# Prompt attention over input rows: probabilities applied before the value weights, and low split parts written in place

## The chip, the cores and the metric

The kernel runs on the 8 NeuronCores of one Trainium2 chip, as one program with different data per core. The metric is the device time of the slowest core, in microseconds. The time before is 1288.79 us, the median of 3 runs (1288.59 to 1331.54). The engines are called PE (TensorE, matmuls), PEld (its weight loads), DVE (VectorE), ACT (ScalarE), POOL (GpSimd) and SP (SyncE, which issues most weight transfers).

## The reference, cut to what matters

Two decoder layers run over a prompt of 16 + 256 rows and over 8 sample sequences of 8 rows. Layer 0 mixes tokens by differential attention, layer 1 by causal pooling; each is followed by a gated MLP (D_MODEL 2048, D_FF 5632). What the change touches is layer 0's attention:

```
u = rmsnorm(h, mix_norm)
q, k, v = split(u @ w_qkv)            # 8 heads, two 128-wide sub-heads each for q and k, v 256 wide
p = softmax(q k^T / sqrt(128) - slope * dist)
a = p[sub 0] - lam * p[sub 1]
o = sum over segments of a @ v        # the sample rows also attend to 2048 cached rows (16 pages of 128)
h += (rmsnorm(o) * 0.8) @ w_o
```

The new keys and values of all rows are outputs too.

## The kernel before, in words

Each core has one sample sequence (8 rows) and 32 own prompt rows. For them it needs 48 prompt rows as queries (32 own, 15 before them for the pooling layer, one more): R0 = 56 query rows. Keys and values are needed for all KEYS = 280 rows (8 + 272), and each core computes them for itself.

All weights stream from HBM in units of 128 x 2048 fp32 (1 MB) through a ring of raw buffers, in the order of `STREAM`: 16 units for the queries, with the first 8 of 16 key units between them; the other 8 key units, each with two pages of cached keys; 16 value units, with 16 pages of cached values among them; 16 units of the output projection wo; then the MLPs and the pooling weights. SP issues the weights, POOL the pages (gathered by an indirect DMA). Six buffers serve up to the value stage; six more (`MORE_FROM`) join as attention's tiles come free, so 12 serve the MLPs.

Every matmul on weights is done in two parts. ACT copies half a unit (1024 columns) to a rounded high part (L778, `split_hi`), DVE subtracts it from the raw data to give the low part (L963, `split_lo`), both into one of four `parts` buffers. PE then multiplies by both. A raw buffer is refilled once its low part is written (`wait_slot`, L664 and L650). ACT may write half n only when PE has used half n - 4 (`half_used`). PE, ACT, DVE and POOL each walk the same written lists of steps, `walk_queries`, `walk_keys`, `walk_values`, then `walk("wo")` and so on; every engine takes its share of a step when its turn comes, in order. `ahead` puts the split of the unit two places further on behind each step.

In the value stage (`walk_values`) a value unit is 128 output features: PE keeps weights as the stationary operand and streams all 280 normalised rows by it (L1347), high weights by high and low rows, low weights by high rows, 48 matmuls a unit. ACT evicts the transposed values (L872). Per head PE turns them to rows (`value_turn`, L1464 and L1469), and multiplies by the head's turned probabilities (`prompt_values`, L1479). Between the halves of the projection stand the steps of the prompt's softmax (`prompt_score` L1448, `prompt_weights` L1131, `prompt_turn` L1456), the sample's softmax (`new_score`, `probs_turn` L1402) and its 16 value pages (`page_half` L1422: the page's high and low parts, 512 columns a matmul), folded at the end (`past_out` L1432). `head_norm` normalises the heads in two groups, 12 and 4 chunks, and wo follows, its matmuls and those of the queries and MLPs at L1290 and their folds at L1302.

Of the kernel before, what the change touches and what calls it, by code (L numbers as in the profile page):

```python
# [15 lines left out]
F32 = mybir.dt.float32  # L16
# [36 lines left out]
TAILK = KEYS - 2 * P  # L53
EXT = STATE + NT
# [5 lines left out]
RAW, MORE = 6, 6  # L60
# [8 lines left out]
U_WO = U_KV + 2 * DC  # L69
# [7 lines left out]
PAGES_AFTER = [0] * 2 + [2] * (NPAGE + 4 - DC) + [1] * (2 * DC - 8 - NPAGE) + [0] * 2  # L77

KEYS_BEHIND = {U_Q + j: i for i, j in enumerate(range(QU // 2, QU))}
EARLY = len(KEYS_BEHIND)  # L80
KEY_PAGES = [0] * EARLY + [2] * (NPAGE + EARLY - DC) + [1] * (2 * (DC - EARLY) - NPAGE)
STREAM = []
# [5 lines left out]
for _i in range(DC):  # L88
    STREAM += [("w", U_KV + DC + _i)]
    STREAM += [("p", NPAGE + sum(PAGES_AFTER[:_i]) + _j) for _j in range(PAGES_AFTER[_i])]  # L90
STREAM += [("w", u) for u in range(U_WO, U_END)]
assert len(PAGES_AFTER) == len(KEY_PAGES) == DC and sum(PAGES_AFTER) == sum(KEY_PAGES) == NPAGE

KEY_SLOTS, PROB_SLOTS, QUERY_SLOTS, VALUE_SLOT = [RAW, RAW + 1], [RAW + 2], [RAW + 3], RAW + MORE - 1
MORE_FROM = {("w", U_KV + DC + 3): KEY_SLOTS, ("w", U_WO + 4): PROB_SLOTS, ("w", U_WO + 6): QUERY_SLOTS,
             ("w", U_WO + RAW + 4): list(range(RAW + 4, RAW + MORE))}

SPLITS = [item for item in STREAM if item[0] == "w" or item[1] >= NPAGE]
# [3 lines left out]
def _plan_slots():  # L102
# [3 lines left out]
    for item in STREAM:  # L106
        turns = MORE_FROM.get(item, []) + turns
        at = turns.pop(0)
        turns.append(at)
        key = (item[0], at)  # L110
# [80 lines left out]
def walk_queries():  # L191
# [4 lines left out]
    for what, n in walk("q"):  # L196
# [6 lines left out]
        if key is not None and not (what == "unit" and n[2] == BLOCKS[n[0]][-1][0]):  # L203
# [3 lines left out]
            yield "kv_out", key  # L207
            key = None
# [24 lines left out]
def walk_values():  # L233

    page = 0
    for v in range(DC):
        i, h = DC + v, v // 2
        unit = ("w", U_KV + i)
        if v == 0:
            yield "score", NPAGE - 1  # L240
        elif v % 2 == 0:
            yield "value_turn", h - 1
        if v == DC - 1:
            yield "head_norm", 0
        yield "half", (i, 0)
        if v == 0:
            yield "new_score", 0
        yield from ahead(unit, 0)
        if v % 2 == 0:
            yield "prompt_score", h  # L250
        if v == 0:
            yield "probs_weights", 0
        if v == 1:
            yield "probs_turn", 0
        if v == 2:
            yield "prompt_turn", 0
        if v == DC - 1:
            yield "prompt_turn", h
        yield "half", (i, 1)
        if v == DC - 1:  # L260
            yield "head_split", 0
        yield "kv_out", i
        if v % 2 and 1 < v < DC - 1:
            yield "prompt_turn", h
        if v == DC - 2:
            yield "past_out", 0
        if v < DC - 1:
            yield from ahead(unit, 1)
        if v % 2 == 0:
            yield "prompt_weights", h  # L270
        if v == 1:
            yield "probs_turn", 1
            yield "probs_turn", 2
        for _ in range(PAGES_AFTER[v]):
            for k in range(2):
                yield "page_half", (page, k)
                yield from ahead(("p", NPAGE + page), k)
            page += 1
        if v == DC - 3:
            yield "past_rows", 0  # L280
        if v % 2 == 0 and v:
            yield "prompt_values", h - 1
    yield "value_turn", H - 1
    yield from ahead(("w", U_WO - 1), 1)
    yield "prompt_values", H - 1
    yield "head_norm", 1
    yield "head_split", 1
# [4 lines left out]
TURN = {}  # L292


def _plan_banks():
    count = [0] * 8

    def turn(use, bank):
        TURN[use] = (bank, count[bank])
        count[bank] += 1  # L300

# [1270 lines left out]
```

## Time and profile before

| | |
|---|---|
| median of 3 runs | 1288.79 us (1288.59 to 1331.54) |
| profiled execution | 1293.91 us, slowest core 1292.1 us (core 2), fastest 1282.2 |
| granted clock of the cores | 0.955 to 0.966 |
| busy on core 2 | PE 1091.0 us (84%), DVE 944.6 (73%), ACT 813.7 (63%), POOL 121.8 (9%) |
| moved | 387.29 MB, mean 300 GB/s |
| low parts L963 | 696, mean 1254 ns |
| high parts L778 | 696, mean 1051 ns |
| value stage | 228 to 412 us; first wo matmul at 412.54 |
| evictions of 512 columns | ACT 590 ns (L812), DVE 687 ns (L1097) |
| one prompt turn, one prompt score on PE | 0.73 us, 0.69 us |

The span is the time from the first to the last instruction of a core; the slices of the page are 32.3 us each. A matmul's own duration (about 400 ns for 512 columns) contains its way through the array; what a group costs PE is the distance from its start to the next group's start, and the rows below that come from the timeline and from the chain of waits are read in that way. In these rows a plain fp32 matmul is recorded as two instructions, one on rounded parts as one. The clock column is the share of full speed that TensorE was granted.

### The profile page before, as it was taken

To read this page: it belongs to the slowest core of one execution; us is meant where nothing else is said; L and a number is where in the kernel's file an instruction comes from. 1 tells how busy PE (TensorE), PEld (TensorE's weight loads), DVE (VectorE), ACT (ScalarE), POOL (GpSimd) and SP (SyncE) were. 2 spreads that over 40 slices of the span, in tenths; PEclk is the share of its full clock that TensorE was granted. 3 is DMA by queue.
4 is the path that set the end of the run, shared out by engine and by line. 5 is a ranking of instruction groups with operands and counts; after the bars stand their busy time and mean duration, and the time that the engine had idled before them with its cause. 6 is when DMAs were issued, how large, how long until landed. Compare 5 with 4: busy or idle time off the path is not lost.

```text
span 1292.1 us, 18728 instructions; the slowest of 8 cores (1282.2 to 1292.1 us)
## 1 busy us (share of the span) xinstructions
PE 1091.0 (84%) x5868; PEld 761.6 (59%) x5868; DVE 944.6 (73%) x1005; ACT 813.7 (63%) x987; POOL 121.8 (9%) x108
## 2 busy tenths in 40 slices
PE   6699999999998979997877777758999877777776
PEld 5499999888997655554544544436454433443333
DVE  6965555465555989998787778775999877777776
ACT  5555343455453768887776766644888866776664
POOL 0601110211000110000000000012000000000000
PEclk9699999999997989999999999976999999999999
DMA  9778886877656999999999999997999999999994
GB/s 281 261 251 238 267 264 221 275 236 254 207 170 205 331 339 335 337 336 340 340 338 339 334 344 339 335 343 255 327 343 342 333 340 339 337 339 338 341 336 161
DMA packets 53854, 387.29 MB, mean 300 GB/s; under 512 B 6160, under 2 KB 6176, under 8 KB 7168
## 3 DMA queue, kind: packets, MB, share of 16 engines
q1 hardware_dynamic: 48672, 351.20, 81.4%
q0 software_dynamic: 4944, 34.85, 8.6%
q8 instruction: 51, 0.84, 0.3%
q14 instruction: 43, 0.35, 0.1%
q10 hardware_dynamic: 144, 0.05, 0.0%
HBM read 384.59 MB, written 1.49 MB: 299 GB/s over the span
## 4 chain that ended last, share of the span: by engine, by line
PE 39%; DMA 34%; DVE 11%; ACT 6%; issue 6%; SPq 3%; POOL 0%; ACTq 0%; DVEq 0%; POOLq 0%
DMA raw<-wdn 15%; DMA raw<-wgu 15%; PE ps L1347 15%; PE ps L1290 13%; DVE parts L963 8%; ACT parts L778 5%; SPq L678 3%; DMA raw<-wpool 3%; PE ps L1383 2%; PE ps L1422 2%; PE ps L1362 1%; PE ps L1302 1%; PE ps L1479 1%; PE ps L1268 1%; PE ps L1325 1%
## 5 line engine op out<-in xcount | busy, mean ns | idle before, releaser
L963 DVE TENSOR_TENSOR parts<-raw,parts 128x1024 fp32r<-128x1024 f32 x696 | 840.4, 1254 | 256.3 <-ACT parts L778 254.6
L778 ACT ACTIVATE parts<-raw 128x1024 fp32r<-128x1024 f32 x696 | 698.1, 1051 | 271.9 <-PE ps L1347 83.5
L1290 PE MATMUL ps<-parts,xs 128*112 128x512 f32 (+1 forms) x1696 | 483.3, 418 | 112.7 <-DVE parts L963 93.2
L1290 PEld LDWEIGHTS ps<-parts,xs 128*112 128x112 f32 (+1 forms) x1696 | 261.6, 170 | 318.6 <-issue 248.3
L1290 PE MATMUL ps<-parts,hid 128*112 128x512 f32 (+1 forms) x704 | 199.3, 410 | 62.5 <-DVE parts L963 62.0
L1347 PE MATMUL ps<-xhi,parts 128*128 128x280 f32 x1024 | 214.8, 298 | 0.0
L1290 PEld LDWEIGHTS ps<-parts,hid 128*112 128x112 f32 (+1 forms) x704 | 102.6, 164 | 155.8 <-issue 129.0
L1347 PEld LDWEIGHTS ps<-xhi,parts 128*128 128x128 f32 x1024 | 167.1, 189 | 4.6 <-issue 3.4
L1347 PE MATMUL ps<-xlo,parts 128*128 128x280 f32 x512 | 149.7, 292 | 0.0
L1347 PEld LDWEIGHTS ps<-xlo,parts 128*128 128x128 f32 x512 | 97.0, 189 | 0.6 <-issue 0.2
L743 POOL TENSOR_TENSOR hid<-hid,hid 128x224 fp32r<-128x224 f32 (+1 forms) x22 | 25.8, 1175 | 492.1 <-ACT hid L935 492.1
L1302 PEld LDWEIGHTS ps<-cst,rows 112*128 112x128 f32 (+1 forms) x512 | 65.1, 196 | 8.5 <-issue 4.6
L1302 PE MATMUL ps<-cst,rows 112*128 112x56 f32 (+1 forms) x512 | 63.4, 277 | 3.0 <-ACT rows L812 2.9
L812 ACT ACTIVATE rows<-ps 112x512 f32<-112x512 f32 (+1 forms) x60 | 35.4, 590 | 47.7 <-PE ps L1290 47.5
L732 POOL TENSOR_TENSOR sq<-h 128x224 f32<-128x224 f32 (+1 forms) x16 | 15.5, 966 | 317.5 <-DVE h L1017 298.3
L863 ACT ACTIVATE keyT<-ps 128x512 f32<-128x512 f32 x32 | 19.0, 593 | 37.2 <-PE ps L1383 37.2
L1383 PE MATMUL ps<-cst,raw 128*128 128x128 f32 x256 | 34.1, 276 | 0.0
L1422 PE MATMUL ps<-parts,probsT 128*128 128x512 f32 x128 | 33.2, 402 | 0.4 <-DVE parts L963 0.2
L1383 PEld LDWEIGHTS ps<-cst,raw 128*128 128x128 f32 x256 | 28.5, 141 | 3.0 <-issue 3.0
L713 POOL DMA_INDIRECT raw<-cache_k,rows_of_page x16 | 16.3, 1017 | 124.8 <-PE ps L1383 64.0
L1422 PEld LDWEIGHTS ps<-parts,probsT 128*128 128x128 f32 x128 | 22.9, 188 | 6.7 <-issue 1.9
L713 POOL DMA_INDIRECT raw<-cache_v,rows_of_page x16 | 18.4, 1148 | 86.5 <-DVE parts L963 85.3
(140 smaller groups left out, 433.8 us busy)
## 6 DMA issues: line engine op xcount, KB each, us to landing
raw<-wgu SPq DMA_DIRECT2D x176, 1024.0 KB, 27.3
raw<-wdn SPq DMA_DIRECT2D x88, 1024.0 KB, 33.5
raw<-wkv SPq DMA_DIRECT2D x32, 1024.0 KB, 7.0
raw<-wq SPq DMA_DIRECT2D x16, 1024.0 KB, 10.2
raw<-wo SPq DMA_DIRECT2D x16, 1024.0 KB, 8.2
raw<-wpool SPq DMA_DIRECT2D x4, 1024.0 KB, 33.0
x_rows<-x SPq DMA_DIRECT2D x4, 560.0 KB, 7.4
k<-k_own POOLq DMA_DIRECT2D x1, 448.0 KB, 6.4
```

What stands on the lines that cost most here:

```text
L678: sp.dma_start(raw[slot][:, :], weight(u)).then_inc(raw_full[slot], 16)
L713: pool.indirect_dma_start(out=raw[slot][:, :], out_offset=None, in_=cache[g // NPAGE], in_offset=bass.IndirectOffsetOnAxis(ap=rows_of_page ...
L743: pool.tensor_tensor(hids[layer][:, at, r:2 * r], hid[:, 0:KG * r].rearrange("p (c t) -> p c t", c=KG), hids[layer][:, at, 0:r].bitcast(F3 ...
L778: act.activation(parts[(n - 1) % SPLIT][:, 0, :], raw[slot][:, HALF * k:HALF * k + HALF], ACT.Copy)\
L812: act.activation(rows[n % 4][0:r, :], ps[block_bank(n)[0]][0:r, :], ACT.Copy).then_inc(y_out, 1)
L863: act.activation(keyT[i % 2][:, BW * g:BW * g + BW], src[:, :], ACT.Copy).then_inc(done, 1)
L963: dve.tensor_tensor(lo, raw[slot][:, HALF * k:HALF * k + HALF], hi.bitcast(F32), ALU.subtract)\
L1290: mm = pe.matmul(ps[bank][0:2 * r, :], stationary[:, c0 + c, :], parts[n % SPLIT][:, part, at:at + BW], start=(k == 0 and c == 0 and part ...
L1302: mm = pe.matmul(out[:, at:at + r], rows[y % 4][0:2 * r, P * c:P * c + P], folds[l][0:2 * r, :], start=True, stop=True)
L1347: mm = pe.matmul(ps[b][:, 0:KEYS], w, rhs[:, c, :], start=(c == 0 and n == 0), stop=(c == DC - 1 and n == 2))
L1383: mm = pe.transpose(out[:, P * e:P * e + P], src[:, at:at + P], ident)
L1422: mm = pe.matmul(ps[2 + 2 * k + c][:, :], probsT[:, page, :], parts[(h - 1) % SPLIT][:, part, BW * c:BW * c + BW], start=(page == 0 and pa ...
```

## The change

The value weights are no longer applied to all 280 rows. By linearity, a head's output is (a x u) Wv, so the probabilities a (turned, with each row's norm rate folded in, as high and low parts pT0, pT1, pT2) are first applied to the raw input rows, which are loaded a second time with rows on the partitions (`x_units`, two units of 1 MB, and `x_last`, 96 rows of 2048 that POOL splits into `x_tail`). That is `x_half`: for each of the 16 feature chunks seven matmuls of 384 to 448 columns (8 heads by 48 or 56 rows) into banks 0 and 1, evicted by ACT and DVE as high and low parts to `mixed`, with the norm gain. Then `v_half` keeps the 112 columns (high and low) of the own rows `xq`, and of the head's mixed rows, as stationary operand and streams 256-wide value weights by them: 16 matmuls of 256 columns a half, 512 in all. `v_out` evicts and `v_fold` folds both, the own values for the output and the head's result.

`value_turn`, `prompt_values`, the evictions of vT and the copies of v_own go. The order changes: after the keys come all scores and the 16 value pages, with the prompt's softmax between their halves, the two x steps after pages 9 and 13, and only then the 16 value units. The last `v_fold` and the second `head_norm` move among the first units of wo (`walk_out`).

The low part is written over the raw data (`low`, an alias of the raw buffers), and `highs` holds four high halves alone. A buffer is refilled once PE has used both halves (`half_used`), not when it is split. The ring begins with 7 buffers instead of 6; six more join (13 instead of 12), the first two at the seventh value unit, two at wo 8, one at wo 10, one at wo 12. The tiles keyT, qT and others have moved.

```diff
-RAW, MORE = 6, 6
+RAW, MORE = 7, 6
+for _i in range(NPAGE):
+    STREAM += [("p", NPAGE + _i)]
+    STREAM += [("x", X_BEHIND[_i])] if _i in X_BEHIND else []
+STREAM += [("w", U_V + u) for u in range(DC)]
+MORE_FROM = {("w", U_V + 6): [PROB_SLOT, TURN_SLOT], ("w", U_WO + 8): FOLDED_SLOTS, ("w", U_WO + 10): [VALUE_SLOT],
+             ("w", U_WO + 12): [OWN_SLOT]}
...
 def walk_values():
+    yield "score", NPAGE - 1
+    yield "new_score", 0
+    for h in range(3):
+        yield "prompt_score", h
+    yield "probs_weights", 0
+    yield "probs_turn", 0
+    yield "probs_turn", 1
+    yield "prompt_score", 3
+    yield "probs_turn", 2
+    for page in range(NPAGE):
+        for k in range(2):
+            yield "page_half", (page, k)
+            yield from ahead(("p", NPAGE + page), k)
+            if k == 0 and page < H:
+                yield "prompt_weights", page
+                yield "prompt_turn", page
+            if k == 1 and page + 4 < H:
+                yield "prompt_score", page + 4
+        if page in X_BEHIND:
+            for k in range(2):
+                yield "x_half", (X_BEHIND[page], k)
+                yield from ahead(("x", X_BEHIND[page]), k)
+    yield "past_rows", 0
     for v in range(DC):
+        h = v // 2
+        yield "v_half", (v, 0)
+        yield from ahead(("w", U_V + v), 0)
         if v == 0:
+            yield "past_out", 0
         elif v % 2 == 0:
+            yield "v_fold", h - 1
+        if v == DC - 3:
             yield "head_norm", 0
+        yield "v_half", (v, 1)
+        yield from ahead(("w", U_V + v), 1)
+        if v % 2:
+            yield "v_out", h
...
+def walk_out():
+    rest = {0: [("v_fold", H - 1), ("head_square", 1)], 1: [("head_norm", 1)], 2: [("head_split", 1)]}
...
-            if kind == "w" or at >= NPAGE:
-                engine.wait_ge(lo_done, halves_n((kind, at), 1))
+            if kind != "p" or at >= NPAGE:
+                engine.wait_ge(half_used, halves_n((kind, at), 1))
...
+                if g == NPAGE + 12:
+                    pool.wait_ge(tail_full, 16)
+                    pool.tensor_copy(x_tail[0:TAILS, :], tail_in[0:TAILS, :]).then_inc(tail_hi, 1)
+                    pool.wait_ge(tail_hi, 1)
+                    pool.tensor_tensor(x_tail[0:32, :], tail_in[0:32, :], x_tail[0:32, :].bitcast(F32),
+                                       ALU.subtract).then_inc(tail_ready, 1)
...
+                elif what == "prompt_score":
+                    act.wait_ge(p_max, n + 1)
+                    act.activation(ps_p[n % 4][:, 0:KEYS], ps_p[n % 4][:, 0:KEYS], ACT.Exp, bias=p_neg_max[n % 4],
+                                   accum_out=p_total[n % 4]).then_inc(p_exp, 1)
...
-                    hi, lo = (parts[(n - 1) % SPLIT][:, e, :] for e in range(2))
+                    hi, lo = highs[(n - 1) % SPLIT][:, :], lows(slot, HALF * k, HALF * k + HALF)
...
+                elif what == "x_half":
+                    for j in range(KG):
+                        c = 8 * u + KG * k + j
+                        out, done = take(("px", c))
+                        out = out[:, 0:H * R0].rearrange("p (h t) -> p h t", h=H)
+                        for t, probs, first in ((0, pT0, 0), (1, pT1, NT)):
...
+                            for m, (w, part) in enumerate(((hi, 0), (hi, 1), (lo, 0))):
+                                mm = pe.matmul(out[:, :, first:R0], w, probs[:, part, :, :],
+                                               start=(t == 0 and m == 0), stop=False)
...
+                elif what == "v_half":
+                    for c in range(first, first + KG):
...
+                        for bank, tokens in ((own, xq[:, c, :]), (both, mixed[:, c, h, :])):
+                            for part, w in enumerate(parts):
+                                mm = pe.matmul(ps[bank][0:2 * R0, 0:VD], tokens, w, start=(c == 0 and part == 0),
+                                               stop=(c == DC - 1 and part == 1))
```

## Rows read from the trace of the kernel before

**Rows 1.** The page, the span in 40 slices of 32.3 us: PE clock and GB/s.
```profile
PEclk9699999999997989999999999976999999999999
GB/s 281 261 251 238 267 264 221 275 236 254 207 170 205 331 339 335 337 336 340 340 338 339 334 344 339 335 343 255 327 343 342 333 340 339 337 339 338 341 336 161
```

**Rows 2.** Windows: stretch, busy per engine (instructions), then PE clock, DMA share, GB/s.
```profile
core 2: us, PE busy (x) PEld busy (x) DVE busy (x) ACT busy (x) POOL busy (x), PEclk, DMA share, GB/s
30.90:48.00 17.10, 10.18 (x24) 6.62 (x25) 16.43 (x11) 7.01 (x8) 9.73 (x4) 0.52 0.86 287
54.80:68.50 13.70, 10.33 (x27) 6.98 (x28) 13.60 (x8) 6.99 (x8) 5.82 (x2) 0.52 0.62 215
68.50:129.00 60.50, 60.50 (x429) 57.36 (x428) 34.90 (x29) 32.14 (x40) 5.03 (x4) 1.00 0.81 248
129.00:228.40 99.40, 99.40 (x1184) 93.70 (x1182) 51.37 (x83) 38.77 (x59) 12.18 (x13) 1.00 0.78 245
228.40:412.50 184.10, 178.07 (x1230) 160.97 (x1227) 101.28 (x137) 92.39 (x156) 20.89 (x19) 0.96 0.71 224
430.00:860.00 430.00, 351.43 (x1432) 218.19 (x1430) 349.33 (x319) 307.12 (x343) 29.56 (x28) 0.98 1.00 338
```

**Rows 3.** Chain that ended last, 225 to 470 us: start, us, what.
```profile
239.81 1.73 PE ps L1402 x16
...
269.13 4.12 PE ps L1422 x16
...
347.82 1.65 PE ps L1479 x12
349.47 6.38 PE ps L1347 x48
...
386.36 4.40 PE ps L1432 x32
```

**Rows 4.** Timeline of SP's queue, 225 to 460 us: start, us, transfers issued.
```profile
348.92 74.08 SPq L678 DMA_DIRECT2D raw<-wo  x16
424.95 33.02 SPq L678 DMA_DIRECT2D raw<-wgu  x13
```

**Rows 5.** Timeline of PE: a value turn, and two folds of wo.
```profile
273.09 0.60 PE L1464 MATMUL ps<-cst,vT 128*128 128x128 f32 x4
...
437.40 0.99 PE L1302 MATMUL ps<-cst,rows 112*128 112x56 f32 x8
...
448.04 0.99 PE L1302 MATMUL ps<-cst,rows 112*128 112x56 f32 x8
```

**Rows 6.** Timeline of DVE, then of ACT, 362 to 378 us.
```profile
363.49 1.23 DVE L963 TENSOR_TENSOR parts<-raw,parts 128x1024 fp32r<-128x1024 f32 x1 [2.00 <-ACT parts L778]
364.63 0.50 DVE L1119 SCALAR_TENSOR_TENSOR prompt_sc<-cst,ps 128x280 f32<-128x280 f32 x1
...
367.82 1.22 DVE L963 TENSOR_TENSOR parts<-raw,parts 128x1024 fp32r<-128x1024 f32 x1 [0.75 <-ACT parts L778]
...
369.30 0.31 DVE L1131 TENSOR_SCALAR pick_w<-cst,small 128x48 f32<-128x48 f32 x1 [0.18 <-DVE small L1127]
...
374.22 1.22 DVE L963 TENSOR_TENSOR parts<-raw,parts 128x1024 fp32r<-128x1024 f32 x1 [2.35 <-ACT parts L778]
...
365.77 0.53 ACT L886 ACTIVATE prompt_sc<-prompt_sc,small 128x280 f32<-128x280 f32 x1 [2.38 <-DVE small L1122]
...
373.06 1.06 ACT L778 ACTIVATE parts<-raw 128x1024 fp32r<-128x1024 f32 x1 [3.03 <-PE ps L1347]
```

**Rows 7.** Timeline of DVE and of POOL, 28 to 70 us.
```profile
49.30 19.12 DVE L963 TENSOR_TENSOR parts<-raw,parts 128x1024 fp32r<-128x1024 f32 x9 [1.23 <-ACT parts L778]
...
30.46 10.17 POOL L695 TENSOR_TENSOR x_rows<-x_rows,rate_q 128x896 f32<-128x896 f32 x4 [28.11 <-DVE rate_q L987]
51.31 6.71 POOL L700 TENSOR_TENSOR xlo<-x_rows,xhi 128x1120 fp32r<-128x1120 f32 x2 [0.31 <-ACT xhi L845]
```

**Rows 8.** Timeline of PE, 36 to 42 us: half a unit of wq.
```profile
35.79 2.02 PE L1290 MATMUL ps<-parts,xs 128*112 128x512 f32 x4 [8.01 <-DVE parts L963]
```

**Rows 9.** DMA issues: transfers, KB each, median us from issue to landing.
```profile
raw<-wgu SPq DMA_DIRECT2D x176, 1024.0 KB, 27.3
...
raw<-wkv SPq DMA_DIRECT2D x32, 1024.0 KB, 7.0
...
raw<-cache_k,rows_of_page POOLq DMA_INDIRECT x16, 7.3
```

More of the change, by code:

```diff
@@ L207, in walk_queries @@
             yield "kv_out", key
+            if key == 0:
+                yield "rate", 0
             key = None
@@ L265, in walk_values @@
[L265 to L292, printed above, removed]
+        yield "v_half", (v, 1)
+        yield from ahead(("w", U_V + v), 1)
+        if v % 2:
+            yield "v_out", h
+        if v == DC - 4:
+            yield "head_square", 0
+        if v == DC - 3:
+            yield "head_split", 0
+def walk_out():
+    rest = {0: [("v_fold", H - 1), ("head_square", 1)], 1: [("head_norm", 1)], 2: [("head_split", 1)]}
+    for what, n in walk("wo"):
+        yield what, n
+        if what == "unit":
+            yield from rest.get(n[2] - U_WO, [])
@@ L312, in _plan_banks @@
     turn(("lam", 0), 7)
-    for order in (walk_queries(), walk_keys(), walk_values()):
+    turn(("rate", 0), 7)
+    for order_n, order in enumerate((walk_queries(), walk_keys(), walk_values(), walk_out())):
         for what, n in order:
             if what == "fold":
-                turn((what, "q", n), 4 + folds % 2)
+                phase = "q" if order_n == 0 else "wo"
+                turn((what, phase, n), 4 + folds % 2)
                 folds += 1
@@ L323, in _plan_banks @@
                 turn((what, n), 6 + n % 2)
-            elif what in ("prompt_score", "past_out"):
-                turn((what, n), 6)
+            elif what in ("prompt_score", "px"):
+                turn((what, n), n % 2)
+            elif what == "x_half":
+                for c in range(KG):
+                    turn(("px", 8 * n[0] + KG * n[1] + c), c % 2)
+            elif what in ("prompt_turn", "past_out"):
+                turn((what, n), 7)
             elif what == "head_norm":
                 turn((what, n), 4 + n)
-            elif what in ("prompt_turn", "prompt_values"):
-                turn((what, n), 7)
-            elif what == "value_turn":
-                turn((what, n, 0), 6)
-                turn((what, n, 1), 7)
-    phase_folds("wo")
+            elif what == "v_half" and n[0] % 2 == n[1] == 0:
+                turn(("own", n[0] // 2), n[0] // 2 % 2)
+                turn(("mixed", n[0] // 2), 6 + n[0] // 2 % 2)
+            elif what == "v_fold":
+                turn((what, n), 2 + n % 2)
     turn(("mean", "gu0"), 6)
@@ L552, in build_program @@
+    assert key_at >= kvx_at + 2 * DC * KEYS * 4
+    raw = [place(f"raw{i}", [P, UNIT], F32, at) for i, at in enumerate(raw_at)]
+    low = [place(f"low{i}", [P, UNIT], F32R, at) for i, at in enumerate(raw_at)]
     ones = place("ones", [P, P])
@@ L816, in blocks @@
                         split(n)
+                    elif phase == "wo" and what in ("v_fold", "head_norm", "head_split"):
+                        attention(what, n)
             for g in range(4):
@@ L922, in _ @@
+                    attention(what, n)
             blocks("wo")
```

858 lines of the change are left out of this document (467 added, 391 removed).

## The prediction

> **What bounds the kernel now.** I read the slices first. From 430 us on it moves about 338 GB/s at a clock of 0.9 or more in nearly every slice [rows 1], and in a window from 430 to 860 the DMA share is 1.00 while TensorE (PE) and VectorE (DVE) have room [rows 2]. Up to 412 us it is the other way round: 245 and 224 GB/s, with PE busy for 99.4 of 99.4 us while the keys are projected and for 178 of 184 us while the values are [rows 2]. So the edit lies in the stretch that PE bounds. The chain of waits in that stretch is PE lines almost alone [rows 3]; DVE is at work for 101 of its 184 us.
>
> What counts for the end is when the weight stream gets going at full rate. Before, the last wo unit is issued by 423.0 us and the first unit of the gated MLP at 424.95 [rows 4]; with a landing of about 8 us wo is all in at 430. From there one unit of 1.05 MB takes 3.1 us at 338 GB/s. The edit is worth what it brings this point forward or puts it back. Behind it the engines have room: from one fold of wo to the next, four units, is 10.64 us [rows 5], 2.7 us a unit, against 12.4 us of DMA.
>
> **PE work in the value stage.** Out go 768 matmuls of 280 columns: 16 units of 48, 6.38 us each [rows 3], 102 us. Out go 8 times value_turn (0.60 us and a smaller one, about 1.0 together [rows 5]) and prompt_values (1.65 [rows 3]): 21 us. In come 512 matmuls of 256 columns. No such shape is in the trace; bounds are 0.11 us (0.99 us for the eight of a fold, 0.12, with 56 columns and a 128-wide weight load, less what the last one adds) and 0.133 us (280 columns). I take 0.12: 61 us. In come 112 matmuls of 384 to 448 columns for the x step; between 0.133 and 0.256 us (16 of 512 columns in 4.12 us [rows 3]), I take 0.2: 22 us. v_fold is 8 times the 0.99 us of a fold [rows 5]. Net, PE has 102 + 21 - 61 - 22 - 8 = 32 us less to do. If PE went on being the bound, that would be the gain.
>
> **The order hides it no longer.** Before, page halves, softmax and turns stood between 3.1 us halves of projection, which covered every wait. After, all 16 pages come first, with nothing of length beside them. I go through the in-order programs of ACT and DVE. K ends at 227.4.
>
> Start-up, to the first split in the page loop. Score 15 and new_score take PE 1.5 us. DVE does the score and three small steps by 231.4; ACT's exponential over 2056 columns is 2.2 us; DVE meanwhile does three prompt scores at 1.05 us each (0.60 from the score to the maximum), then inverse and weights, until 235.3. PE: probs_turn twice 1.73 [rows 3], prompt score 0.7. DVE and ACT then finish prompt score 3, and the first high part of the loop starts at about 242. 15 us, against PE work of 6.5.
>
> Pages 0 to 3. The high part of page p+2 needs the half buffer that page p frees, and every engine works in order. From one high part 0 to the next [rows 6]: the low part starts 1.16 after the high part did (373.06 to 374.22); from the low part's start to the pick weights' end 1.7 (367.82 to 369.61, less a gap); to PE 0.25. Call that instant zero. PE turns (0.8), then does the second page half (1.03), so ACT begins high part 1 at 1.85; low part 1 starts at 3.0; DVE's score starts 1.14 later (363.49 to 364.63) at 4.15; ACT's exponential 1.14 behind that (to 365.77) at 5.3, is 0.53 long, and only then comes the next high part: 5.9 with the hand-over. 1.16 + 1.7 + 0.25 + 5.9 = 9.0 us a page, 36 us. PE has 3.6 us of work in it: two page halves 2.06, turn 0.8, score 0.7.
>
> Pages 4 to 7: no score, the cycle closes on DVE, whose next low 0 starts where the score did: 1.7 + 0.25 + 4.15 = 6.1 us a page, 24 us. Pages 8 to 15: DVE's two lows, 2.4 us, 20 us. The x step: per chunk PE 1.4 us, then ACT 0.59 and DVE 0.68 (a 512-column eviction) in two alternating banks, so (1.4 + 1.5)/2, some 1.5 us a chunk, 24 us. Sum at the full clock: 242 + 36 + 24 + 20 + 24 + 2 for the crossings = 348.
>
> POOL now copies and subtracts x_tail (2048 columns, one pass of each). Its 896-column multiply takes 2.5 us (four in 10.17 [rows 7]), so some 4 and 6 us. The cover is gone there: nine lows in 49.30 to 68.42, beside four POOL subtractions, took 19.1 us where nine alone take 11 [rows 7]; I add 6, bounds 0 and 10. The Trainium skill (SBUF — State Buffer, the shared port pair) says such an operation locks the pair for its whole length and the other engine blocks fully; by that the term would be the full 10 us.
>
> The clock. The granted clock was 0.52, that is mostly 1.2 GHz, in 30.9 to 48 and 54.8 to 68.5, where PE issued 24 and 27 large matmuls with gaps, and 1.00 in 68.5 to 228.4 where it never stopped [rows 2]. PE would be at work 3.6 of 9.0 and 2.9 of 6.1 us, which is like the former. At 1.2 GHz four matmuls take 2.02 us instead of 1.15 [rows 8], so turn and page half add 1.5 us to each of eight cycles, 12, and the first dense work after them, until the clock is back, 5. Bounds 0 and 25. The Trainium skill (TensorE: Matmul & The Clock Gate, HAM oscillation) says that a PE with bursts between waits is throttled again at each wait; by it I would take the whole 25.
>
> The value stage then: 61 + past_out 4.4 + seven folds 7 + head norm 1.5 + 2 until the DVE chain of the head norm lets the last low go. The burst of 32 small past_out matmuls was followed by 10 us at half clock before (389 to 399), and takes 4.4; I add 4. 80 us. V ends at 348 + 6 + 17 + 80 = 451, against 411 now.
>
> **From there to the end.** Nine buffers then hold wo 0 to 7, so wo 8 is issued at V's end and gu unit 0 lands 8 units plus the ramp later: V's end + 27 us. Before, wo was all in at 430, which corresponds to V's end at 403. 451 - 403 = +48. The second head norm moves into wo's first units; it delays PE there as it does now (426.0 for the first block), under the stream. Releasing a buffer when PE has used it, rather than when it is split, holds some two units longer; 13 buffers against 12 plus 4 half buffers. In the stream this costs nothing, since over eight stay in flight (27.3 us from issue to landing [rows 9]). In the one stop of the stream, the pooling layer, where a slice falls to 255 GB/s [rows 1], one unit less is a 3 us longer stop. x_units and x_last are 2.9 MB more; they come in the PE/DVE-bound stretch and are hidden; in the stream they would be 9 us. The low part written in place has the same read and write sizes, so 1.21 us as now. K stage: see the last rival. Memsets of half a microsecond lie in DVE's wait for gains at the start. Everything: +51 us on the profiled span of 1292.1, 4.0%. That execution took 1293.9, the median is 1288.8; by the ratio, 1339; I say **1338**.
>
> **Rivals.**
> 1. The chain is shorter or the clock holds (chance 0.2): without the 17 us of clock, the 6 of POOL and 4 after past_out, +24; 1302 to 1325. For: 430 to 860 has PE idle a quarter of the time at 0.98. That point decides at the cycle: if pages 0 to 7 take 7.5 us on average or less.
> 2. Faster or equal (0.12): PE stays the bound. Page stage 33 + turns 6 + scores 6 + x 22 + start-up 15 = 82, V 76: V ends at 386, 17 us ahead of 403, 1263 to 1295, at 1275. It decides if ACT and DVE run ahead of PE, that is if pages 0 to 7 take under 3.6 us. Against: the order of yields makes each high part wait for the exponential before.
> 3. It isn't the stage at all (0.1): something in the stream or start compensates, 1285 to 1305.
> 4. Worse (0.13): in the K stage the ring of 7 with K weights held until PE is done leaves four buffers for key pages. K_i is issued only when the second page of unit i-3 is turned, about 8 us ahead of its split, with landings of 7.0 (weights) and 7.3 us (key pages) [rows 9]. If it lands later, ACT stands still with the turn evictions behind it, PE next: 1 to 4 us in eight units; up to 1390.
>
> **Chances and range.** Forecast 0.45 (1325 to 1362). A change under 2% can't be told from none: 1263 to 1314.6. Faster by over 2%: 0.04, the edge of rival 2. Same: the rest of 2, rival 3 and half of 1, 0.28. Slower: 0.68. The range 1288 to 1362 leaves out most of 2 and of 4.
>
> **What would show it.** PE idle in big pieces after 228 us, waiting for pick weights on DVE; pages 0 to 3 at 9 to 10.5 us each, 4 to 7 at 6 to 7.6; PE clock at 0.5 there; x chunks at 1.5 us; V halves at 1.9 us; first value half at about 371; first unit of the gated MLP issued at about 465 (V's end + 14, as now 411 and 425). Wrong if DVE and ACT are idle in the page stage while PE is busy, or if the first gu issue comes before 425.

## The result, and the profile after

The changed kernel takes **1362.57 us** (median; 1359.91 to 1363.19) against 1288.69 us for the kernel before, a ratio of **1.0578, interval 1.0557 to 1.0598**. The forecast was 1338 us: the side was right, the size was not, and the time lies just above the end of the range. Ratios below are each to the kernel before, timed beside it. The experiments ran on two chips, where the kernel before takes 1299.3 to 1299.7 us (numbers 1 to 4, 8 and 9) and 1299.0 us (5 to 7 and 10), so ratios are what compares. After itself was timed only beside the 1288.69, and "so many us less" below is the difference of two ratios, times 1299: it carries both intervals, about 5 us for numbers 2, 4, 5 and 6 and more for 3, 7 and 8. Executions in which a die's cores ran at a lower clock are left out of the ratios; the profile of number 6 is one (0.80 to 0.82 on all cores), and only one page of its loop is read from it.

In the profiled execution core 1 is the slowest at 1361.3 us; the median of the cores is 1354 us. Stage ends below are medians of the eight cores, read from the first and last matmul of each line; "V" is the value projection, "loop" the time from the first half of page 0 to that of page 8. In the column of before, V ends with its last projection matmul; the 411 us of the prediction also hold the last head's turn, values and norm.

| us | before | forecast | after |
|---|---|---|---|
| last matmul of the key projection | 227.6 | 227.4 | 241.5 |
| start-up, to the first page half | | 15 | 17.2 |
| loop | | 60, + 12 clock, + 6 POOL | 82.3 |
| pages 8 to 15 with the x step | | 46, + 5 clock | 45.0 |
| V | | 80 | 93.1 |
| end of V | 404.5 | 451 | 477.9 |
| end of V to the end | 883.9 | 892 | 876.6 |

First the slices of the page of after, which answer to [rows 1] (slices of 34 us here):

```profile
PEclk9699998765989998999999989997699999999999
GB/s 283 245 233 237 228 259 162 161 121 89 192 287 210 167 241 346 348 333 344 340 341 346 332 346 346 335 347 331 306 333 348 332 347 344 334 347 337 346 346 192
```

There are four slices of 89 to 162 GB/s (204 to 340 us) with the clock falling from 0.8 to 0.5. Before, the lowest slice up to V's end was 170 GB/s, and the clock 0.9 there [rows 1]. The windows say the same by engine (stretch; busy time of PE, PEld, DVE, ACT, POOL with instructions; PE clock, DMA share, GB/s), as in [rows 2]:

```profile
129.00:242.00 113.00, 104.49 (x1169) 97.51 (x1168) 53.26 (x86) 39.99 (x61) 19.54 (x17) 0.97 0.69 224
...
245.00:300.00 55.00, 31.91 (x151) 20.74 (x139) 23.62 (x49) 16.64 (x35) 6.66 (x7) 0.67 0.42 138
300.00:345.00 45.00, 24.90 (x92) 17.25 (x92) 22.21 (x33) 13.33 (x26) 10.34 (x6) 0.58 0.26 94
...
400.10:471.00 70.90, 58.56 (x479) 56.65 (x478) 40.10 (x42) 33.62 (x48) 0.00 (x0) 1.00 0.62 219
...
500.00:860.00 360.00, 299.77 (x1216) 186.47 (x1215) 294.77 (x271) 265.19 (x299) 27.72 (x22) 0.97 1.00 340
```

PE, which was at work for 99.4 of 99.4 us while the keys were projected [rows 2], now has 8.5 us of gaps there (129 to 242 us); in the loop no engine is busy for 60% of the time; and in V PE has 12 of 71 us free. Three places, then, and the loop is only one of them.

**The loop.** One page cycle, in the timelines of DVE, ACT and PE (start, us, engine, line, operation; in brackets the idle time before it and what ended it):

```profile
286.67 1.23 DVE L1000 TENSOR_TENSOR low<-raw,highs 128x1024 fp32r<-128x1024 f32 x1 [1.76 <-ACT highs L810]
...
288.14 0.31 DVE L1178 TENSOR_SCALAR pick_w<-cst,small 128x48 f32<-128x48 f32 x1 [0.18 <-DVE small L1174]
...
293.23 1.23 DVE L1000 TENSOR_TENSOR low<-raw,highs 128x1024 fp32r<-128x1024 f32 x1 [1.65 <-ACT highs L810]
294.49 0.51 DVE L1166 SCALAR_TENSOR_TENSOR prompt_sc<-cst,ps 128x280 f32<-128x280 f32 x1
...
295.64 0.53 ACT L915 ACTIVATE prompt_sc<-prompt_sc,small 128x280 f32<-128x280 f32 x1 [2.51 <-DVE small L1169]
...
296.17 1.04 ACT L810 ACTIVATE highs<-raw 128x1024 fp32r<-128x1024 f32 x1
...
288.60 1.06 PE L1557 MATMUL ps<-pick_w,prompt_sc 128*128 128x48 f32 x4 [4.24 <-DVE pick_w L1178]
...
299.24 1.06 PE L1557 MATMUL ps<-pick_w,prompt_sc 128*128 128x48 f32 x4 [4.43 <-DVE pick_w L1178]
```

Read it as a circle: low part (286.67), pick weights (288.14), turn on PE (288.60), page half, high part 1, low part (293.23), score on DVE, exponential on ACT (295.64), and only behind it the next high part (296.17); the next turn is at 299.24. That is 10.6 us, and PE waits 4.3 of them for the pick weights. This is the circle of the prediction, which had 9.0 at full clock and 1.5 for the clock. On this core pages 0 to 3 took 9.2, 11.9, 10.6 and 10.6 us, 42.3 in all against 42 forecast.

**The key projection.** The chain of waits of after, which was PE lines alone in this stretch before:

```profile
209.63 1.31 POOL raw L744
211.21 10.70 DMA raw<-cache_v,rows_of_page
222.05 1.07 ACT highs L810
225.18 1.08 PE ps L1472 x4
226.27 2.81 PE ps L1437 x12
229.84 7.90 DMA raw<-cache_v,rows_of_page
237.88 1.07 ACT highs L810
241.64 1.56 PE ps L1437 x12
```

Value pages 0 and 1 are gathered late, and their splits stand in ACT's program ahead of the evictions of the key turns. Why late, the timeline of POOL shows, first of before, then of after:

```profile
206.83 0.94 POOL L713 DMA_INDIRECT raw<-cache_v,rows_of_page  x1 [3.08 <-DVE parts L963]
...
208.43 0.94 POOL L744 DMA_INDIRECT raw<-cache_k,rows_of_page  x1 [9.47 <-PE ps L1437]
...
211.21 0.94 POOL L744 DMA_INDIRECT raw<-cache_v,rows_of_page  x1 [0.27 <-issue]
229.84 0.94 POOL L744 DMA_INDIRECT raw<-cache_v,rows_of_page  x1 [17.69 <-PE ps L1437]
```

Before, POOL waited for a split (DVE); now it waits for PE's projection (L1437), since a buffer is free only when PE has used it. In the ring of seven, key page 14 takes the buffer of key unit 13, value page 0 stands behind it in POOL's program, and value page 1 takes the buffer of key unit 14. DVE had written the low parts of these two units by 186.2 and 198.2 us; PE was done with them at about 208 and 229. The timeline of ACT shows both in order: the split, then the eviction that PE had been waiting for.

```profile
222.05 1.06 ACT L810 ACTIVATE highs<-raw 128x1024 fp32r<-128x1024 f32 x1 [8.38 <-DMA raw<-cache_v,rows_of_page]
223.01 0.58 ACT L896 ACTIVATE keyT<-ps 128x512 f32<-128x512 f32 x1
```

**V.** From the chain and the timelines of DVE and PE:

```profile
446.38 5.75 PE ps L1606 x48
452.21 1.07 ACT highs L810
455.08 1.07 PE ps L1614 x8
...
453.38 1.23 DVE L1000 TENSOR_TENSOR low<-raw,highs 128x1024 fp32r<-128x1024 f32 x1 [0.67 <-ACT highs L810]
454.52 0.42 DVE L1202 TENSOR_SCALAR rows<-ps 112x256 f32<-112x256 f32 x1
...
465.78 2.25 DVE L1018 RECIPROCAL rate<-rate 128x336 f32<-128x336 f32 x1 [1.96 <-ACT rate L824]
```

48 matmuls of 256 columns in 5.75 us are 0.12 us each, as taken. But before the fold (455.08) PE stands still: the output of the own tokens (454.52) stands behind a high and a low part on DVE, and the fold stands in PE's program directly behind the half that frees the buffer for them. A head takes 9.77 us where the sum had 7.7 and 1.

### The profile page after: what moved, and what is told of

It is laid out like the page before. It is cut to its first block, busy times and chain, and to the rows that moved or that the text cites. A ratio compares the mean times of both kernels' runs of the same rounds, so it can differ in the third digit from the quotient of the medians.

```text
span 1361.3 us, 18476 instructions; the slowest of 8 cores (1349.5 to 1361.3 us)
## 1 busy us (share of the span) xinstructions
PE 1093.7 (80%) x5686; PEld 750.1 (55%) x5686; DVE 972.9 (71%) x1049; ACT 824.5 (61%) x991; POOL 129.6 (10%) x110
## 4 chain that ended last, share of the span: by engine, by line
PE 34%; DMA 31%; DVE 12%; issue 8%; ACT 8%; SPq 6%; POOL 0%; DVEq 0%; ACTq 0%; another core or an unknown queue 0%; POOLq 0%
DMA raw<-wdn 14%; DMA raw<-wgu 12%; PE ps L1374 12%; DVE low L1000 7%; PE ps L1437 7%; ACT highs L810 7%; SPq L703 5%; PE ps L1606 4%; PE ps L1514 2%; DMA raw<-wpool 2%; PE ps L1472 2%; DMA raw<-cache_v,rows_of_page 1%; PE ps L1581 1%; PE ps L1385 1%; PE ps L1351 1%
## 5 line engine op out<-in xcount | busy, mean ns | idle before, releaser
L1000 DVE TENSOR_TENSOR low<-raw,highs 128x1024 fp32r<-128x1024 f32 x700 | 852.4, 1264 | 278.7 <-ACT highs L810 277.0
L810 ACT ACTIVATE highs<-raw 128x1024 fp32r<-128x1024 f32 x700 | 704.6, 1051 | 298.1 <-DMA raw<-wdn 74.7
L1374 PE MATMUL ps<-highs,xs 128*112 128x512 f32 (+1 forms) x784 | 331.0, 422 | 98.9 <-DVE low L1000 74.0
L1374 PE MATMUL ps<-low,xs 128*112 128x512 f32 (+1 forms) x784 | 313.7, 400 | 0.0
L1374 PEld LDWEIGHTS ps<-highs,xs 128*112 128x112 f32 (+1 forms) x784 | 129.2, 165 | 260.9 <-issue 230.0
L1374 PE MATMUL ps<-highs,hid 128*112 128x512 f32 (+1 forms) x352 | 148.9, 423 | 57.7 <-DVE low L1000 57.2
L1374 PEld LDWEIGHTS ps<-low,xs 128*112 128x112 f32 (+1 forms) x784 | 130.2, 166 | 32.5 <-issue 1.9
L1374 PE MATMUL ps<-low,hid 128*112 128x512 f32 (+1 forms) x352 | 140.9, 400 | 0.0
L1437 PE MATMUL ps<-xhi,highs 128*128 128x280 f32 x256 | 78.5, 307 | 0.1
L1437 PE MATMUL ps<-xhi,low 128*128 128x280 f32 x256 | 75.7, 296 | 0.0
L1437 PE MATMUL ps<-xlo,highs 128*128 128x280 f32 x256 | 75.6, 295 | 0.0
L1374 PEld LDWEIGHTS ps<-low,hid 128*112 128x112 f32 (+1 forms) x352 | 58.2, 165 | 14.2 <-issue 0.5
L1437 PEld LDWEIGHTS ps<-xhi,highs 128*128 128x128 f32 x256 | 49.5, 193 | 0.9 <-issue 0.5
L1437 PEld LDWEIGHTS ps<-xlo,highs 128*128 128x128 f32 x256 | 49.5, 194 | 0.3
L1437 PEld LDWEIGHTS ps<-xhi,low 128*128 128x128 f32 x256 | 49.4, 193 | 0.0
```

What stands on the lines that cost most here:

```text
L810: act.activation(highs[(n - 1) % SPLIT][:, :], raw[slot][:, HALF * k:HALF * k + HALF], ACT.Copy)\
L1000: dve.tensor_tensor(lo, raw[slot][:, HALF * k:HALF * k + HALF], hi.bitcast(F32), ALU.subtract)\
L1374: mm = pe.matmul(ps[bank][0:2 * r, :], stationary[:, c0 + c, :], w, start=(k == 0 and c == 0 and part == 0), stop=(k == last and c == KG - ...
L1437: mm = pe.matmul(ps[b][:, 0:KEYS], w, rhs[:, c, :], start=(c == 0 and n == 0), stop=(c == DC - 1 and n == 2))
```

## The experiments

In the order of what they settle. Line numbers in the kernels differ by a few from after's. "..." in a diff stands for lines left out.

**1. The in-place low parts alone**, in the kernel before, with a ring of after's size (7, later 13 buffers, joining where before's did) and after's time of release:

```
-RAW, MORE = 6, 6
+RAW, MORE = 7, 6
...
-    parts = [place(f"parts{i}", [P, 2, HALF], F32R) for i in range(SPLIT)]
+    highs = [place(f"highs{i}", [P, HALF], F32R) for i in range(SPLIT)]
...
+    low = [...]        # the same bytes as raw, as F32R
...
-                engine.wait_ge(lo_done, halves_n((kind, at), 1))
+                engine.wait_ge(half_used, halves_n((kind, at), 1))
```

> The kernel before with one part of the change alone: low parts written over the raw data, four high halves, buffers released when PE has used them, 7 buffers first and 13 in all. Theory (order of work and waits in attention cost the time, the buffers only through the two late value pages): within 1% of before, 1283 to 1302 us, since here value weights, issued by SP and not behind two gathers, follow the keys; the stream from 450 us on stays at 338 GB/s. Rival (holding buffers until PE is done is what costs): K stage 8 to 14 us longer here too, 1300 us or more. Second question: the changed kernel's stream runs at 341 GB/s against 338; if in-place writing or the 13th buffer is the reason, it shows here as 341 and 1280 to 1285 us.

Ratio 1.0016 (0.9996 to 1.0035). So in the order of before, writing in place and releasing a buffer later cost at most 0.35% of the 5.8%. It is not without trace: the key projection ends at 233.1 (227.6 for before, on another chip), 5.5 us later where the rival had 8 to 14, with one late weight unit in its chain (start, us, what),

```profile
216.53 8.60 DMA raw<-wkv
```

the mechanism of the fourth rival, once; V ends 5.7 us later than before's did, and the ratio hardly shows it. This doesn't clear the late release in the new order, where gathered pages follow the keys and come late by it (above): the new order with the old release was not run, and what the two do together is not separated. The stream runs at 336 GB/s from 430 to 860; in the window from 560 to 890 numbers 2, 3 and 4, with the larger ring too, run at 335 to 336 on this chip. So the larger ring, which I had thought of as the reason for after's 340, doesn't give 340 here; the kernel before has no profile on this chip.

**2. Splits of value pages 0 and 1 behind the key projection.**

```
-            if k % 2:
+            if k % 2 and i < DC - 2:
                 yield from ahead(("w", U_KV + i), k // 2)
+            elif k % 2:
+                held += list(ahead(("w", U_KV + i), k // 2))
         yield "kv_out", i
+    yield from held
```

> The changed kernel, with the splits of value pages 0 and 1 moved from inside key units 14 and 15 to behind unit 15. Theory: the stall of 14 us in the K stage is ACT waiting for these gathers ahead of the turn evictions; K ends near 229 to 231 us instead of 241 to 243, the start-up grows by the splits, 2 to 4 us, and the total falls 8 to 13 us, ratio to before 1.047 to 1.052. Rival (the ring of 7 starves the keys themselves): K still ends after 238 us and the ratio stays 1.056 to 1.060.

Ratio 1.0525 (1.0497 to 1.0552), 7 us less, one short of the 8 to 13 expected. The projection ends at 230.0, not 241.5; the four splits then stand in the start-up, now 19.9. The chain is PE alone up to the end, then ACT's held split:

```profile
226.52 1.01 PE ps L1455 x32
227.53 1.02 PE ps L1475 x8
228.55 1.55 PE ps L1440 x12
230.49 1.06 ACT highs L813
```

Page 0's gather is issued much as in after (at 208.5, against 211.2); page 1's comes at 218.3 instead of 229.8, because PE, which releases its buffer, no longer stands still. So 11.5 of the key stage's 14 us are late gathers with the turn evictions behind their splits; 2.5 are left.

**3. The chain of the loop cut shorter**: the prompt turn directly after the first page half, and the pick weights one page earlier.

```
             yield "page_half", (page, k)
-            yield from ahead(("p", NPAGE + page), k)
             if k == 0 and page < H:
-                yield "prompt_weights", page
                 yield "prompt_turn", page
+            yield from ahead(("p", NPAGE + page), k)
+            if k == 0 and page + 1 < H:
+                yield "prompt_weights", page + 1
```

> The changed kernel with the prompt's steps in another order in the page loop: the turn of head p directly behind the first page half, ahead of the split, and the pick weights of head p+1 one page earlier. Nothing is left out. Theory (ACT and DVE in order make the cycle): the weights-turn-copies part of the chain comes off the split's path, pages 0 to 3 fall from 10.6 us to 6 to 8, pages 4 to 7 from 8.2 to 5 to 7, total 14 to 25 us less, ratio 1.038 to 1.047. Rival 1 (pages arrive too late, or the DMA ring bounds the loop): no change, 1.056 to 1.060. Rival 2 (PE at 1.2 GHz is the bound): at most 5 us less.

Ratio 1.0389 (1.0311 to 1.0466), 25 us less, the largest single one. The interval is wide because one of four runs took 1361.74 us beside 1341.92 to 1343.43; the other three alone would give about 32. The loop falls by 31 us, from 82.3 to 51.4, with the same work in it. The granted clock of the loop rises too, from 0.62 to 0.75 (medians of the cores), so a part of the 31 is the clock; how much is not separated. In its PE timeline the turns now follow each other at 6.3 to 6.8 us, with little or no wait:

```profile
262.63 1.06 PE L1559 MATMUL ps<-pick_w,prompt_sc 128*128 128x48 f32 x4 [0.99 <-DVE pick_w L1180]
...
269.38 1.06 PE L1559 MATMUL ps<-pick_w,prompt_sc 128*128 128x48 f32 x4 [0.23 <-DVE pick_w L1180]
...
275.71 0.96 PE L1559 MATMUL ps<-pick_w,prompt_sc 128*128 128x48 f32 x4
```

**4. The clock.** Twelve extra matmuls of 512 columns (never read) ahead of each of the first four prompt turns, eight ahead of the others, where PE waits anyway.

```
...
+                    for _ in range(12 if n < 4 else 8):
+                        pe.matmul(ps[6][:, :], xhi[:, 0, 0:P], xhi[:, :, :]...[:, 0:BW],
+                                  start=True, stop=True)
                     pe.wait_ge(p_pick, n + 1)
```

> The changed kernel with work added: 12 (heads 0 to 3) or 8 (heads 4 to 7) rounded matmuls of 512 columns into the idle bank 6, in PE's wait ahead of each prompt turn; their result isn't used. Theory: these 80 matmuls, 19 us at the full clock, lie in idle time and lift the granted clock in the page loop from 0.5 to 0.65 to 0.9 or more; the loop's eight cycles get 1 to 1.5 us shorter each, total 6 to 14 us less, ratio 1.047 to 1.053. Rival (the clock isn't in the chain): total unchanged or up to 5 us more, 1.058 to 1.062.

Ratio 1.0532 (1.0503 to 1.0561), 6 us less, with more work for PE; its interval just touches that of after (from 1.0557), and the stage ends carry the reading. The windows (as above) show the clock, against 0.67 and 0.58 in after:

```profile
245.00:300.00 55.00, 42.91 (x187) 30.27 (x188) 24.92 (x52) 18.38 (x39) 4.42 (x5) 0.78 0.42 139
300.00:340.00 40.00, 25.48 (x119) 19.34 (x119) 24.09 (x32) 15.36 (x26) 11.96 (x7) 0.83 0.31 116
```

The loop is 75.5 us, 6.8 less, where I had expected 8 to 12: the clock came back only in part, from 0.62 to 0.83 over the loop (medians of the cores). That the clock is a term is shown; its full size, 12 in the forecast, is only bounded from below. The Trainium skill (TensorE: Matmul & The Clock Gate, HAM oscillation) has it that a PE that works in bursts between waits is throttled again and again; the trace agrees, with 0.67 and 0.58, between the two levels of 0.5 (1.2 GHz) and 1 (2.4 GHz). The 25 us that I would have taken by it were not reached: the whole loop was 22 us above the 60 of the full clock, and about 6 of these were POOL.

**5. V's order**: the own tokens' output ahead of the next split, and the fold behind the second half of the next unit.

```
-        elif v % 2 == 0:
-            yield "v_fold", h - 1
         yield "v_half", (v, 1)
-        yield from ahead(("w", U_V + v), 1)
         if v % 2:
             yield "v_out", h
+        yield from ahead(("w", U_V + v), 1)
+        if v and v % 2 == 0:
+            yield "v_fold", h - 1
```

> The changed kernel with the value stage reordered: the eviction of a head's two banks goes ahead of the split behind it, and each fold goes behind the second half of the next unit instead of the first. Nothing is left out. Theory: of the 93 us of the value stage, 7 times 1.0 to 1.1 us are PE waiting for DVE's eviction ahead of a fold, and 2 to 3 us of the 5.7 us wait at the head norm go too; V stage 82 to 86 us, total 7 to 11 us less, ratio 1.049 to 1.053. Rival (256-column matmuls are slower than 0.12 us and fill the stage): V stage and ratio unchanged, 1.056 to 1.060.

Ratio 1.0492 (1.046 to 1.0523), 11 us less; V takes 78.6 us instead of 93.1, below the 80 of the forecast and the 82 to 86 that I expected here. In the chain PE has no gap, 8.45 us a head:

```profile
413.65 0.83 PE ps L1614 x8
414.48 7.60 PE ps L1606 x64
422.08 0.83 PE ps L1614 x8
422.92 7.62 PE ps L1606 x64
```

**6. The x tail's split off POOL**: ACT and DVE do it at prompt 5.

```
-                    pool.tensor_copy(x_tail[0:TAILS, :], tail_in[0:TAILS, :]).then_inc(tail_hi, 1)
...
-                    pool.tensor_tensor(x_tail[0:32, :], ..., ALU.subtract).then_inc(tail_ready, 1)
+                    if n == 5:
+                        act.activation(x_tail[0:TAILS, :], tail_in[0:TAILS, :], ACT.Copy).then_inc(tail_hi, 1)
...
+                    if n == 5:
+                        dve.tensor_tensor(x_tail[0:32, :], ..., ALU.subtract).then_inc(tail_ready, 1)
```

> The changed kernel with the split of the last 24 input rows (copy of 96 x 2048, subtraction of 32 x 2048) taken from POOL and given to ACT and DVE, behind the turn of head 5. Theory: page 6's cycle of 14.2 us against 8.2 of its neighbours is DVE slowed by POOL; it falls to 8.3, while page 5 gets 3 to 4.5 us longer for the work itself; net 1 to 3 us less, ratio 1.055 to 1.057. Rival (the 14 us are POOL holding back a page): page 6 also falls, but then low parts in page 6 took 1.23 us all along; here the trace of both decides.

Ratio 1.0524 (1.0491 to 1.0558), 7 us less where I expected 1 to 3; the interval just touches that of after. The page in question, page 6, takes 9.3 us instead of 14.2, though PE's clock was lower in this profile. In after's timelines of POOL and the chain one sees what it was:

```profile
323.14 1.90 POOL L737 CAST x_tail<-tail_in 96x2048 fp32r<-96x2048 f32 x1
325.19 5.29 POOL L739 TENSOR_TENSOR x_tail<-tail_in,x_tail 32x2048 fp32r<-32x2048 f32 x1 [0.15 <-POOL x_tail L737]
...
322.68 1.66 DVE low L1000
...
326.05 5.51 DVE low L1000
```

A low part that takes 1.23 us elsewhere takes 5.51 us and ends at 331.56, 1.1 us behind the end of POOL's subtraction at 330.48: it did its work after POOL's. The Trainium skill (SBUF — State Buffer, Who interferes with whom) says that a DVE instruction with two SBUF inputs and a POOL instruction that reads SBUF don't share, and that the later one waits for the whole of the other; the trace agrees here. The forecast's 6 us came out (page 6 cost 5.9 more than page 7), by operations that were shorter (7.2 us in all, not 10) and blocked more fully than I had taken.

**7. Numbers 2, 3 and 5 together.**

> The changed kernel with three edits together: late splits of value pages 0 and 1, the prompt's steps reordered in the page loop, the value stage reordered. Theory: they are separate waits on one path, so the savings add: 7 + 25 + 9 = 41 us, ratio 1.024 to 1.030; K ends at 230, start-up 20, pages 0 to 7 in 51, 8 to 15 with x 45, V 84 us: V ends at about 430. Rival (another bound comes up, pages landing late): 1.032 or more.

Ratio 1.0188 (1.0127 to 1.0248), 51 us less than after, where the three alone give 7 + 25 + 11 = 43. The 8 us between lie within the intervals, and 32 in place of the 25 (number 3) would close most of them. The end of V is at 426.7.

**8. Number 6 added to it.**

> All the order mends in one kernel (splits of value pages 0 and 1 behind K unit 15, prompt turn straight after the first page half, weights one page earlier, own-token output ahead of the next split and folds one unit later), and besides the split of the x tail taken from POOL and done by ACT and DVE at prompt 5. My theory (the costs are separate places of one chain and add up): the kernel with the same order mends and the tail on POOL had ratio 1.019; the page that lies beside the POOL operations falls by 3 to 5 us, so 1.014 to 1.017. Rival (the tail's cost is hidden once the chain is shorter, because ACT and DVE are now the bound of the cycle and have to do the split themselves): 1.018 to 1.021.

Ratio 1.0174 (1.0105 to 1.0243). The interval doesn't decide between the two expectations. The stage ends say that the loop loses 2.0 us (51.5 to 49.5) and V ends 5.0 us earlier, at 421.7, of which 2.7 are gone by the end. DVE's share of the tail takes 2.28 us in its timeline, where POOL's subtraction took 5.29.

**9. Extra matmuls in the shortened loop**, six ahead of each turn.

> The kernel above with six extra matmuls of 512 columns (their result is never read) ahead of each of the eight prompt turns, so that PE has no long idle time in pages 0 to 7. My theory (half clock stretches PE's share of the chain in the shortened loop too; at 6.4 us a page the six take 1.4 us at full clock and lie in the wait for the pick weights of 2.6 us): the loop's granted clock rises from 0.70 to 0.85 or more, the loop loses 2 to 5 us, ratio 0.002 to 0.004 below the kernel above. Rival (in the shorter loop the extra matmuls reach into the chain, and the clock is no term of it): the same or up to 0.004 above. A sum of all mends that reached 1.00 or less would say that the value stage's saving is there to be had; I expect about 1.011, still slower than before.

Ratio 1.0187 (1.0155 to 1.0219), and the loop is 2.5 us longer (52.0), though the clock rises: windows of number 8 (core 0), then of this one (core 4), from 250 to 302 us.

```profile
250.00:302.00 52.00, 36.85 (x172) 23.52 (x171) 35.79 (x68) 26.94 (x54) 9.37 (x9) 0.79 0.48 166
```
```profile
250.00:302.00 52.00, 43.21 (x203) 29.12 (x203) 33.71 (x64) 23.32 (x48) 7.38 (x8) 0.86 0.45 146
```

The clock rose as I expected, from 0.75 to 0.88 over the loop (medians of the cores), but the loop didn't get the 2 to 5 us shorter: the filler reaches into the chain, as the rival had it. The two ratios don't differ beyond their intervals. Extra matmuls gained something only where PE waited 4 us a page (number 4).

**10. The prompt softmax moved into the key projection**: numbers 2 and 5, and scores, weights and turns of prompts 0 to 6 in key units 8 to 15, where PE is the bound and the waits have cover.

```
             yield "quarter", (i, k)
+            if k == 0 and i > EARLY:
+                yield "prompt_weights", i - EARLY - 1
+                yield "prompt_turn", i - EARLY - 1
+            if k == 2 and i < DC - 1:
+                yield "prompt_score", i - EARLY
...
```

> The changed kernel with late splits of value pages 0 and 1, the value stage reordered, and the prompt's softmax moved into the key stage: scores of heads 0 to 6, weights and turns between the quarters of key units 8 to 15, that of head 7 in the start-up. Nothing is left out. Theory (the cost is the missing cover, not the new matmuls): K stage 8 to 10 us longer for 7 scores and turns on PE, start-up 14 to 18, then 16 pages without prompt steps at 2.5 to 3.3 us, 40 to 53 us, x 25, V 84: V ends at 405 to 420, ratio 1.000 to 1.013. Rival (the new order is bound by pages arriving, 1.05 MB each, as the ring of 7 empties): pages at 4 us or more and ratio over 1.02.

Ratio 1.0129 (1.0097 to 1.0162), the lowest of all, though the intervals of numbers 7 and 8 reach into it, and still slower than before. The loop falls to 26.2 us, but the projection ends at 247.0: 17 us later than in number 2, where I had expected 8 to 10. The start-up, with prompt 7 in it, takes 22.5 us where I had expected 14 to 18. A window of this kernel (of the others between 150 and 230 us PE is at work for 17.9 to 18.4 in 20) shows that PE isn't full there any more:

```profile
190.00:210.00 20.00, 17.42 (x192) 15.97 (x190) 11.07 (x23) 8.22 (x18) 4.50 (x4) 1.00 0.62 211
```

## Why the prediction was off

**Right: the bound and the place.** Behind 500 us the stream is the bound as before, at 340 GB/s with DMA at 1.00. All of the loss arises ahead of it. The 32 us of PE work that the forecast took out are not seen in the total: PE is busy for 1093.8 us against 1091.0, a part of it at the lower clock.

**Right: the loop's circle.** Pages 0 to 3 came out at 42.3 us against 42 forecast, with the wait that was named, and number 3 shows the order as the cause: the same operations in another order take 31 us less, the clock that they get back included. Pages 4 to 7 took 40 against 36.

**Right: POOL (6) and V's matmul (0.12 us).** The clock was right in kind; number 4 gives at least 6.8 of the 12 in the loop.

**Wrong: "K ends 227.4."** The fourth rival named the mechanism (a late landing, ACT standing still with turn evictions behind it), but priced it as eight units of 1 to 4 us through the weights, gave it 0.13 and left the term at nothing in the forecast. What landed late were value pages 0 and 1, not the weights: their gathers stood behind buffers that PE had still to use (POOL's waits of 9.47 and 17.69 us), and the first took 10.7 us to land. The ring's late release is in the cause, then, as the rival said, but in two places of one kind, not in eight. It cost 14.1 us; number 2 takes back 11.5 of them. The forecast walked through the programs of ACT and DVE for the page stage only, not for the last two key units, into which the new order puts splits of gathered pages.

**Wrong: V, "61 + 4.4 + 7 + 1.5 + 2 + 4".** Sized as PE work with a few additions, 80 us; 93.1 measured, and 78.6 in the other order (number 5). The step that failed is that the fold was costed at its own 1 us, without asking whom it waits for: in front of it lay the wait for DVE's eviction behind the split parts, seven times 1.3 us (9.77 a head against 8.45 in number 5), and the head norm's chain of DVE steps (a reciprocal of 2.25 us and five small ones) in front of one fold.

**Start-up, "15".** 17.2. In the chain of after stands one row of half clock, 7.06 us for the two turns that took 1.73 each before [rows 3]; the clock was costed for the loop but not for its start:

```profile
252.93 7.06 PE ps L1491 x32
```

**Misses on the other side.** Pages 8 to 15 with the x step took 45.0, not 51. And behind V the sum had 892 us where 876.6 passed. In sum the end of V is 14 + 2 + 4 - 6 + 13 = 27 us later than forecast, and 15.5 come back behind it. So two misses partly cancel, by luck: without the 15.5 the time would have been near 1378. By my estimate some 8 of the 15.5 are the rate of the stream, 340 instead of 338 GB/s and less of a stop at the pooling layer (306 against 255 GB/s in the slowest slice, though the slices are cut differently); on the chips of the experiments all changed orders take 887 to 892 us for this part and number 1 takes 884.5. Why after's run was quicker here isn't settled. To this the spread of the cores adds 5: the slowest is 7 us above the median, before it was 2. The first unit of the gated MLP was issued at 499.8 us on the slowest core, where 465 was forecast.

**What is left of the 5.8%.** The order and the tail's place account for 4.0 points (number 8), 1.7 are left. They are the stretch from the key projection's end to V's. Before, it was 177 us with PE at work for 174. In number 7, whose V ends 22 us later than before's (another chip), start-up 20, loop 51.5, pages 8 to 15 with x 45 and V 81 make 197 us with PE at work for 168, at a clock of 0.66 and 0.70 in the first 72. To win, softmax and mixing would have to lie beside some PE-bound work; V as written can't be it, since it needs the mixed rows, and in the key projection (number 10) the softmax cost 17 us. That no order wins is not shown, only that these don't.

## What to carry to other kernels

Work that PE no longer does can be worth nothing if it was the cover for chains between ACT and DVE: before counting saved matmuls, ask what stood beside them and where that goes. Walk through the in-order program of every engine at each seam, the last units of the stage ahead included, and for each small PE step note which eviction it waits for and what stands ahead of that. A buffer that is released later delays whatever the new order puts behind it, even if the same release cost nothing in the old order. Where a cycle is made of hand-overs, the order of its steps can be worth more than their durations: moving three steps gave 25 us here, all of PE's saved work 32 on paper.

## What the runs showed of the hardware

- A granted clock of 0.81 that is no mixture of 0.5 and 1. In after's window from 91.8 to 106.9 us PE was at work without a gap and the clock read 0.81, between two stretches of 1.00; matmuls of 280 columns started a steady 0.144 us apart there, and 0.129 in the stretch ahead of it. Six of the eight cores show such a stretch, cores 2 and 3 don't; no run here shows what sets it off:

```profile
80.00:91.80 11.80, 11.80 (x88) 11.36 (x87) 6.93 (x6) 5.62 (x7) 0.00 (x0) 1.00 0.71 236
91.80:106.90 15.10, 15.10 (x94) 14.17 (x94) 8.55 (x8) 8.04 (x10) 0.00 (x0) 0.81 0.66 238
106.90:120.00 13.10, 13.10 (x95) 12.42 (x95) 6.04 (x5) 6.21 (x7) 1.65 (x2) 1.00 0.65 228
```

- Two page gathers landed 10.7 and 7.9 us after issue, where POOL issued three within 3 us; the median of the 16 value pages is 7.7 us in this run and 8.2 before.
- The same program took 1288.7 us beside the changed kernel and 1299.0 to 1299.7 in the experiments on chips 8 and 12 (0.8%), which is as much as some of the effects looked for here.
